# Value projection by tiles on three weight pieces, and routing tables and gathers ahead of the last shared tiles, in a conv/attention/MoE trunk

### What is the reference?

```python
def moe_ffn(x, ...):                      # 64 experts, top 8, hidden 256
    scores = sigmoid(xt @ router_w)
    _, idx = top_k(scores + router_bias, 8)
    gate = take(scores, idx); gate = gate / sum(gate) * 2.5
    # tokens sorted by expert, each expert's list padded to blocks of 128 rows
    def expert_block(tok, e):
        h = silu(xt[tok] @ w_gate[e]) * (xt[tok] @ w_up[e])
        return h @ w_down[e]
    routed = segment_sum(expert_blocks * row_gate, row_tok)
    shared = (silu(xt @ sw_gate) * (xt @ sw_up)) @ sw_down
    return routed + shared
# layer 0: x = ln(a*x + conv_module(x)); x = ln(a*x + moe_ffn(x))
# layer 1: kv = x @ w_kv; x = ln(a*x + attention(x, kv)); x = ln(a*x + moe_ffn(x))
```

### Which lines change?

The value projection takes tile 0 to 3 one after another on the first three pieces, then the other pieces as before; the first three pieces are split before the norm. In each MoE the table products stand before the last shared tile's gate/up product, the first two gathers before its hidden product on GpSimd; expert 0's weights lie in slots 3, 4, 5 and are split among the shared tiles; TensorE's first expert product stands before the second block's transpose; the etab transfers are issued before the last two acc stores. The gather always names 128 rows, without the reads that chose 48 to 128. WL0 and WL1 change places.

```diff
-        WL = (WL0, WL1)
+        WL = (WL1, WL0)
...
-            slot = (i if i < n_first else i - n_first) % SLOTS
-            if key == ("sd", 1):
-                slot = 2
+            slot = (i if i < n_first else i - n_first + 2) % SLOTS
...
SyncE:
-                            load(slot, slot // 3)
+                            load(slot, 1 - slot // 3)
                     if used is s_mix[l]:
                         store_acc(0)
                         store_acc(1)
+                        sp.wait_ge(s_tab, 2 * l + 2)
+                        (etab stored, erow loaded)
                 store_acc(2)
                 store_acc(3)
-                (etab stored, erow loaded)
...
-                        load(3 * s + c, e)
+                        load(3 - 3 * s + c, e)
...
-                    load(3 * s + 2, e)
+                    load(5 - 3 * s, e)
GpSimd:
-                for n in range(NT):
+                for n in range(NT - 1):
+                    shared_hidden(n)
...
                 def gather(b, s):
-                    slots = some_slots(b)
                     pool.tensor_copy(IDXG[:, s:s + 1], IDX[:, bass.ds(b, 1)]).then_inc(s_ic[l], 1)
...
-                    def rows(r):
-                        pool.indirect_dma_start(XG[0:r, s, :], None, xrows,
-                                                bass.IndirectOffsetOnAxis(IDXG[0:r, s:s + 1], axis=0),
-                                                bounds_check=T - 1, oob_is_err=False).then_inc(s_ga[l][s], 16)
-
-                    by_size(slots, rows)
+                    pool.indirect_dma_start(XG[:, s, :], None, xrows, bass.IndirectOffsetOnAxis(IDXG[:, s:s + 1], axis=0),
+                                            bounds_check=T - 1, oob_is_err=False).then_inc(s_ga[l][s], 16)
...
                 gather(0, 0)
                 gather(1, 1)
+                shared_hidden(NT - 1)
ScalarE:
+                shared_gate_up(2)
+                shared_down(1)
+                act.wait_ge(s_tab, 2 * l + 2)
+                weights_high(0, 0, 0)
+                shared_gate_up(3)
+                shared_down(2)
+                shared_down(3)
+                act.wait_ge(s_ax[1], 2 * l + 2)
+                act.wait_ge(s_xr[l], 16 * NT)
+                rows_high(0, 0)
+                weights_high(1, 1, 0)
                 silu(0, 0)
+                rows_high(1, 1)
...
-            norm_round(1)
-            for j in range(PIECES - 1):
+            for j in range(PIECES):
                 piece_high(j)
+            norm_round(1)
VectorE:
+                dve.wait_ge(s_sgu[l], NT)
+                weights_low(0, 0)
+                add_shared(2)
+                add_shared(3)
+                dve.wait_ge(s_ax[1], 2 * l + 2)
+                dve.wait_ge(s_xr[l], 16 * NT)
+                rows_low(0, 0)
+                weights_low(1, 1)
                 hidden(0, 0)
+                rows_low(1, 1)
...
-            norm_round(1)
-            for j in range(PIECES - 1):
+            for j in range(PIECES):
                 piece_low(j)
+            norm_round(1)
TensorE:
-                sh_gate_up(3)
                 for n in range(NT):
                     pe.wait_ge(s_pj[l], n + 1)
                     (8 table products)
+                sh_gate_up(3)
                 sh_down(2)
                 sh_down(3)
...
                 rows_T(0, 0, 0)
+                gate_up(0, 0)
                 rows_T(1, 1, 0)
-                gate_up(0, 0)
...
-            for n in range(NT):
-                x_T(2 * NT + n)
-            pe.wait_ge(s_xta, 3 * NT)
-            pe.wait_ge(s_xtv, 3 * NT)
-            for j in range(n_v):
+            x_T(2 * NT)
+            x_T(2 * NT + 1)
+            for n in range(NT):
+                pe.wait_ge(s_xta, 2 * NT + n + 1)
+                pe.wait_ge(s_xtv, 2 * NT + n + 1)
+                for j in range(PIECES):
+                    if n == 0:
+                        pe.wait_ge(s_pl, j + 1)
+                    last = v_part(j, n)
+                    if n == NT - 1:
+                        last.then_inc(s_v, 1)
+                if n + 2 < NT:
+                    x_T(2 * NT + n + 2)
+            for j in range(PIECES, n_v):
```

More of the change, by code:

```diff
@@ L381, in moe @@
                         store_acc(1)
+                        sp.wait_ge(s_tab, 2 * l + 2)
+                        sp.dma_start(etab[l].rearrange("(a b) -> a b", b=1), etmp[:, 1:2]).then_inc(s_et, 16)
+                        sp.wait_ge(s_et, 16 * (l + 1))
+                        sp.dma_start(erow[:, E:NB], etab[l:l + 1, :]).then_inc(s_er, 16)
                 store_acc(2)
                 store_acc(3)
[L384 to L387, removed]
                 sp.wait_ge(s_er, 16 * (l + 1))
@@ L530, in moe, with shared_hidden @@
                 link(pool.memset(XG[:, 0:2, :], 0.0))
-                for n in range(NT):
+                def shared_hidden(n):
                     pool.wait_ge(s_ssl[l], 2 * n + 2)
@@ L656, in moe @@
                 A(SC, PS[:, 0, 0:256].rearrange("p (n e) -> p n e", n=NT), ACT.Sigmoid).then_inc(s_sc, 1)
[L657 to L680, removed]
+                def shared_gate_up(n):
+                    act.wait_ge(s_sgu[l], n + 1)
+                    if n >= 2:
+                        act.wait_ge(s_sh[l], n - 1)
+                    A(SLs[:, n % 2, :], PS[:, 4 + n % 2, 0:F], ACT.Silu).then_inc(s_ssl[l], 1)
+                    A(UPs[:, n % 2, :], PS[:, 4 + n % 2, F:2 * F], ACT.Copy).then_inc(s_ssl[l], 1)
@@ new lines, in shared_down @@
+                def shared_down(m):
+                    act.wait_ge(s_sht[l], m + 1)
+                    if m >= 2:
+                        act.wait_ge(s_sy[l], 2 * (m - 1))
+                    A(HTs[:, m % 2, :], PS[:, 6, 0:F], ACT.Copy).then_inc(s_she[l], 1)
+                    for h in range(2):
+                        act.wait_ge(s_sy[l], 2 * m + h + 1)
+                        if m >= 2 and h == 0:
+                            act.wait_ge(s_ax[0], 2 * l + m - 1)
+                        A(YS[:, m % 2, h * 512:(h + 1) * 512], PS[:, 7 if h == 0 else 3, :], ACT.Copy).then_inc(s_sye[l], 1)
@@ L688, in weights_high @@
                     for c in range(2):
-                        act.wait_ge(s_mw[l][3 * s + c], it * 16 + 16)
-                        A(WH[:, s, c, :], W[:, 3 * s + c, :], ACT.Copy).then_inc(s_wh[l], 1)
+                        act.wait_ge(s_mw[l][3 - 3 * s + c], it * 16 + 16)
+                        A(WH[:, s, c, :], W[:, 3 - 3 * s + c, :], ACT.Copy).then_inc(s_wh[l], 1)
                 def silu(b, s):
@@ L709, in step @@
                     out_low(b, s)
-                for s in range(2):
-                    rows_high(s, s)
-                    weights_high(s, s, 0)
+                shared_gate_up(0)
+                shared_gate_up(1)
+                shared_down(0)
+                shared_gate_up(2)
+                shared_down(1)
+                act.wait_ge(s_tab, 2 * l + 2)
+                n = act.value_load(extra[0:1, 0:1], min_val=0, max_val=OVER // 2) + E // 2
+                weights_high(0, 0, 0)
[6 more added lines that the diff above has]
+                weights_high(1, 1, 0)
                 silu(0, 0)
+                rows_high(1, 1)
                 step(0, 0, 0, True)
@@ L772, in piece_high @@
                 A(PH[:, j % PIECES, :], RAW[:, j % PIECES, :], ACT.Copy).then_inc(s_ph, 1)
-            for j in range(PIECES - 1):
+            for j in range(PIECES):
                 piece_high(j)
+            norm_round(1)
             for j in range(n_v):
-                piece_high(j + PIECES - 1)
+                if j >= 1:
+                    piece_high(j + PIECES - 1)
                 if j % 4 == 3:
@@ L974, in moe, with add_shared @@
                 dve.wait_ge(s_tab, 2 * l + 2)
-                for m in (2, 3):
+                n = dve.value_load(extra[0:1, 0:1], min_val=0, max_val=OVER // 2) + E // 2
+                def add_shared(m):
                     dve.wait_ge(s_sye[l], 2 * m + 2)
@@ L979, in moe @@
                                            ALU.mult, ALU.add).then_inc(s_ax[1], 1)
-                n = dve.value_load(extra[0:1, 0:1], min_val=0, max_val=OVER // 2) + E // 2
-                dve.wait_ge(s_ax[1], 2 * l + 2)
-                dve.wait_ge(s_xr[l], 16 * NT)
                 def rows_low(b, s):
@@ L993, in weights_low @@
                         dve.wait_ge(s_wh[l], b * 2 + 1 + c)
-                        v.tensor_tensor(WL[s][:, c, :], W[:, 3 * s + c, :], WH[:, s, c, :].bitcast(F32),
+                        v.tensor_tensor(WL[s][:, c, :], W[:, 3 - 3 * s + c, :], WH[:, s, c, :].bitcast(F32),
                                         ALU.subtract).then_inc(s_wl[l], 1)
@@ L1022, in step @@
                     out_high(b, s)
-                for s in range(2):
-                    rows_low(s, s)
-                    weights_low(s, s)
+                dve.wait_ge(s_sgu[l], NT)
[6 more added lines that the diff above has]
+                weights_low(1, 1)
```

(35 more changed lines are left out.)

### What does the profiler show before the change?

The page is one execution under the profiler, slowest core; times in us unless marked ns, Lnnn a source line. Parts: engine busy times, 40 slices in busy tenths (PEclk is TensorE's granted clock), DMA queues, the critical chain, the costliest instruction groups (busy, mean ns, idle before and its releaser), DMA issues.

```text
span 2564.8 us, 35605 instructions
## 1 busy us (share of the span) xinstructions
PE 2316.4 (90%) x9437; PEld 1623.7 (63%) x9437; DVE 1611.3 (63%) x1745; ACT 1069.0 (42%) x1207; POOL 744.0 (29%) x690
## 2 busy tenths in 40 slices
PE   8848979999999999959999999797999999999994
PEld 4313556666666666649988888455666666666663
DVE  5773566666666666542377887536666666666665
ACT  3442135545555555422243333112455455555552
POOL 4760124434334433300000000003344343433332
PEclk9968889999999999979999999889999999999997
DMA  6210359999999999743322223033999999999994
GB/s 209 66 33 0 123 201 344 349 332 348 344 347 351 322 360 346 242 126 93 90 75 74 80 85 117 9 115 128 345 352 356 329 350 346 350 349 338 349 334 134
DMA packets 189297, 592.57 MB, mean 231 GB/s; under 512 B 18781, under 2 KB 88453, under 8 KB 153908
## 3 DMA queue, kind: packets, MB, share of 16 engines
q1 hardware_dynamic: 165140, 517.92, 56.1%
q0 software_dynamic: 24096, 73.88, 12.3%
HBM read 547.11 MB, written 51.38 MB: 233 GB/s over the span
## 4 chain that ended last, share of the span: by engine, by line
DMA 32%; PE 32%; POOLq 12%; issue 10%; DVE 4%; POOL 3%; ACT 1%; SPq 0%; DVEq 0%; ACTq 0%
DMA acc<-BIG,IDXS 29%; PE PS L1452 10%; POOLq L545 10%; PE PS L1436 5%; PE PS L1234 4%; PE PS L1268 2%; DMA BIG<-xrows,IDXG 2%; PE PS L1343 2%; PE PS L1364 1%; POOL IDXG L571 1%; PE PS L1465 1%; PE PS L1490 1%; POOL IDXS L585 1%; PE PS L1287 1%; PE PS L1477 1%
## 5 line engine op out<-in xcount | busy, mean ns | idle before, releaser
L994 DVE TENSOR_TENSOR WL<-W,WH 128x2048 fp32r<-128x2048 f32 x276 | 620.3, 2289 | 190.5 <-ACT WH L690 190.5
L690 ACT ACTIVATE WH<-W 128x2048 fp32r<-128x2048 f32 x276 | 512.4, 1907 | 6.7 <-DMA W<-in_exp_w_gate 4.2
L1364 PE MATMUL PS<-W,BIG 128*128 128x512 f32 x1104 | 502.8, 599 | 2.0 <-DVE BIG L1006 2.0
L1343 PE MATMUL PS<-WH,XH 128*128 128x512 f32 x1104 | 444.7, 403 | 0.7 <-DVE XL L987 0.7
L1343 PE MATMUL PS<-WH,XL 128*128 128x512 f32 x1104 | 433.0, 392 | 0.0
L1343 PE MATMUL PS<-WL,XH 128*128 128x512 f32 x1104 | 431.0, 390 | 0.0
L594 POOL DMA_INDIRECT acc<-BIG,IDXS x138 | 326.2, 2364 | 334.0 <-issue 309.1
L1364 PEld LDWEIGHTS PS<-W,BIG 128*128 128x128 f32 x1104 | 201.7, 193 | 204.4 <-issue 201.8
L987 DVE TENSOR_TENSOR XL<-PS,XH 128x1024 fp32r<-128x1024 f32 x138 | 169.0, 1225 | 129.6 <-ACT XH L684 129.6
L1343 PEld LDWEIGHTS PS<-WH,XL 128*128 128x128 f32 x1104 | 208.0, 188 | 45.5
L1343 PEld LDWEIGHTS PS<-WL,XH 128*128 128x128 f32 x1104 | 208.9, 189 | 39.5
(11 more groups left out here) (233 smaller groups left out, 2988.9 us busy)
## 6 DMA issues: line engine op xcount, KB each, us to landing
W<-in_exp_w_gate SPq DMA_DIRECT2D x138, 1024.0 KB, 6.8
W<-in_exp_w_up SPq DMA_DIRECT2D x138, 1024.0 KB, 8.7
W<-in_exp_w_down SPq DMA_DIRECT2D x138, 1024.0 KB, 7.9
RAW<-in_w_kv SPq DMA_DIRECT2D x48, 512.0 KB, 3.7
RAW<-in_attn_w_q SPq DMA_DIRECT2D x24, 512.0 KB, 3.7
W<-in_conv_w_in SPq DMA_DIRECT2D x8, 1024.0 KB, 11.4
acc<-BIG SPq DMA_DIRECT2D x9, 512.0 KB, 3.7
W<-in_conv_w_out SPq DMA_DIRECT2D x4, 1024.0 KB, 6.5
```

What stands on the lines that cost most here:

```text
L690: A(WH[:, s, c, :], W[:, 3 * s + c, :], ACT.Copy).then_inc(s_wh[l], 1)
L994: v.tensor_tensor(WL[s][:, c, :], W[:, 3 * s + c, :], WH[:, s, c, :].bitcast(F32), ALU.subtract).then_inc(s_wl[l], 1)
L1343: last = mm(PS[:, 3 + s, :].rearrange("p (a b) -> p a b", a=2), a, w, start=(k == 0 and i == 0), stop=(k == KT - 1 and i == 2))
L1364: last = mm(PS[:, 5 + h, :], HTm[:, s, k * P:(k + 1) * P], wd[:, k, h * 512:(h + 1) * 512], start=(k == 0), stop=(k == 1))
```

### How fast was the old version?

| | |
|---|---|
| median of 3 runs | 2566.35 us (2561.06 to 2572.14) |
| the profiled execution | 2566.5 us, span 2564.8 us |
| mean granted TensorE clock | 0.957 |
| PE busy | 2316.4 us (90%) |
| DVE, ACT, POOL busy | 1611.3, 1069.0, 744.0 us |
| software DMA queue (gathers, scatters) | 24096 packets, 73.88 MB |
| all DMA | 592.57 MB, mean 231 GB/s |

### What was expected?

The prediction took the kernel as bound in its two expert loops (about 1,480 of 2,566 us), TensorE almost without gaps and DMA always busy. Savings of 10 + 3 + 6 = 19 us gave 2547 us, range 2515 to 2575.

### Did it help?

The kernel now needs 1.1% less time.

| | before | after |
|---|---|---|
| median | 2568.46 us (2559.35 to 2585.74, 8 runs) | 2542.85 us (2522.72 to 2559.95, 8 runs) |
| ratio | | 0.9886, 95% interval 0.9841 to 0.9931 |
| profiled execution | 2566.5 us, span 2564.8 | 2522.7 us, span 2521.0 |
| packets, MB of the gather and scatter queue | 24096, 73.88 | 31920, 73.91 |

The account below looks back on a forecast made before the run.

Parts of the forecast that it names:

- the start of the experts: Up to each layer's first expert product: 6 us saved in layer 0, about 2 in layer 1, 1 more in each; 10 us.
- the value projection: Value products after the norm: three weight pieces come before the norm, first tile ready near 1125, last near 1140; 3 us saved.
- the expert loops: Both layers' loops over expert blocks: earlier gathers cut TensorE's 81.1 us wait for gathered rows; 6 us counted.
- a gather issued about 2 us sooner in each block: Expert blocks: without four slot reads and branches each gather is issued perhaps 2 us earlier, taking most of the 81.1 us wait.
- the DMA engines are full: Both layers' block loops: DMA engines busy all the time, a reason to count only 6 us of gain there.
- the scatters wait for each other: Both layers' block loops: each scatter waits for another, a further reason to count only 6 us of gain there.
- The descriptors of skipped rows: Gathers: about 57 extra per block cost 0.25 us in each of 138 blocks, 35 us: 2588 us; slower by over 0.5%: 0.15.
- table 1.7 us earlier: Layer 0, before the first expert product: the routing table is ready 1.7 us sooner, first piece of the count to about 357.
- VectorE's pause of 1.69 us: Routing table: VectorE builds the one-hot tiles without pause except for 1.69 us, so the table gains little.
- the norm wait about 10 us for them: Before the value products: the three weight pieces land about 10 us after the norm could start.

### Why was the prediction right in its sum and wrong in its terms?

The forecast was 2547 us, 19 us under the 2566 us of before (10 us from the start of the experts, 3 from the value projection, 6 from the expert loops); measured were 2542.85 us against 2568.46 us, a ratio of 0.9886 (0.9841 to 0.9931). The main cause is one part of the change: each of the 138 row gathers lost four register reads of slots, and the branches on them, from GpSimd's queue. With that part alone put into the kernel before, the time was 2548.16 us, ratio 0.9886 (0.9847 to 0.9925), and 0.9916 by the medians of all runs; with that part alone taken out of the changed kernel, 2574.9 us, ratio 1.0007 (0.9979 to 1.0035). With the reads alone put back ahead of the gathers, without branches, it was 2566.29 us, ratio 0.9981 (0.9947 to 1.0016): the reads, and neither the branches nor the number of rows, make up nearly all of it.

**The loops: 6 us foreseen, about 23 us found.** The forecast took the mechanism rightly (a gather issued about 2 us sooner in each block, so that TensorE stops waiting for rows) but put its size too low. Measured, the gather follows the scatter by 3.7 instead of 5.1 us on average, TensorE's wait for rows fell from 81.1 to 26.6 us, and in the profiled executions the loops lost 26.1 and 15.3 us of 730.8 and 750.7. In the medians about 23 us are left for them, an estimate: the 25.6 us less the 3.2 us that the pair of traces shows for the value projection. The forecast kept it small for two reasons that the runs do not bear out. First, the forecast held "the DMA engines are full" against it. Their busy share was 1.0 before and after, yet in windows of 100 us in layer 0 with a share of 0.98 or more they moved 339 to 349 GB/s before and 348 to 373 after (the last window of the loop after stood at 0.90 and 317): a busy share of 1.0 says that something is always under way, not that no more could be moved. Second, it counted only the wait in front of the transposes as gain, and held against it that the scatters wait for each other. That wait shrank as well: GpSimd's queue was 12% of the chain that ended last, its issue time 10% and the landings of scatters 29%, and they are 1%, 4% and 9% after; the scatter starts 1.8 instead of 3.0 us behind the copy of its product.

**The descriptors of skipped rows: no cost found.** The forecast's strongest reason for a slower kernel, 2588 us, was that rows that the gather now names and then skips put 57 more descriptors per block on the DMA queues, at 35 us in all. Their number came as said: 31920 packets against 24096, 7824 more, 57 for each of 138 gathers. But the queue's packets took 12.4% of the 16 engines' 2521 us where they had taken 12.3% of 2565, no more time in all, and the kernel before with 128 rows always named, and without the reads, had the whole gain, ratio 0.9886.

**The start of the experts: 10 us foreseen, none found.** The forecast had the first expert product at 357 us in layer 0 and 2 to 3 us sooner in layer 1. It came 1.7 us sooner in layer 0 (361.1 instead of 362.8 us) and, counted from the start of the shared expert, 1.6 us later in layer 1. The step that failed first is "table 1.7 us earlier": it took VectorE's pause of 1.69 us in building the routing table for one that would vanish if the table products stood earlier. They did start earlier, at 323.67 instead of 326.66 us, but the shared tile's product that used to run right before them now came behind, so TensorE had been idle for 4.20 us, and the first 16 products took 5.37 us instead of 2.61. VectorE paused 1.79 us, and the indices were ready at 340.56 instead of 340.79 us. The windows of the changed kernel show the clock (columns: window, us, busy us of TensorE, its weight loads, VectorE, ScalarE, GpSimd, granted clock, DMA share, GB/s):

```profile
323.70:326.30 2.60, 2.60 (x8) 2.60 (x9) 2.57 (x3) 0.00 (x0) 0.00 (x0) 0.50 0.50 202
```

and those of the kernel before:

```profile
319.80:326.60 6.80, 6.80 (x17) 2.97 (x17) 6.73 (x6) 0.60 (x1) 2.97 (x1) 1.00 0.19 77
326.70:329.30 2.60, 2.60 (x18) 2.60 (x17) 0.88 (x3) 0.66 (x2) 0.76 (x1) 1.00 0.55 161
```

After the gap the granted clock is 0.50, 1.2 GHz, where before it was 1.00, 2.4 GHz, with TensorE busy right up to the table products. The Trainium skill (TensorE: Matmul & The Clock Gate, Part 1: The HAM clock gate) says the same of an array that has been idle, that it runs at 1.2 GHz; the trace agrees, by 0.50 and the doubled duration (5.37 instead of 2.61 us). Behind the table then came what had been moved there: 6.88 us of the last shared tile, two down products of 3.71 us with idle times of 0.81 and 0.74 us ahead of them, 1.72 us idle, a transpose of 1.17 and splitting of 1.03 and 1.24 us, so that the first expert product started at 361.06 us. The forecast had named the pieces and came out 4 us short: 1.4 us of it is the table's, and 1.72 us the idle time between the last down product and the transpose, which its list does not have. In layer 1 the table was ready 0.5 us sooner, and 21.4 us passed from its last product to the first expert product, where it had been 19.3 us before, with the wait of 5.83 us for the gather in it. Moving the shared tile behind the table only moved the idle time. With the new gather alone, in the old order, the first expert product came at 359.5 us in layer 0 and 74.4 us behind the shared expert's start in layer 1, no later than in the whole change (361.1 and 76.5 us).

**The value projection: 3 us foreseen, 3.2 us found.** Three weight pieces are now split before the norm, and the forecast had the norm wait about 10 us for them, the first tile ready early all the same, and 3 us left. In the traces the norm's first instruction comes 20.9 us behind the start of the last expert product (1086.74 - 1065.8) where it had come 10.2 us behind it (1103.8 - 1093.6), so 10.7 us later; the first value product comes 5.2 us sooner; and the value products last 2.0 us longer, with the first three pieces' products now taken between the norm's steps and the fourth piece landing only at 1115.6 us; which of these makes them longer was not tried. 5.2 - 2.0 = 3.2 us. This is read from one pair of traces; it is too small for the timed runs, and the kernel without the new gather, which has it, shows no gain beyond its interval.

So the sum was near by luck: one term was 10 us too high and another some 17 us too low.

**What limits GpSimd's queue.** Putting the same four reads behind the gather's issue instead of ahead of it made the kernel 4.3% slower than the kernel before (2683.59 us): eight reads in a row took 5.9 us, GpSimd's round from scatter to scatter grew to 11.6 us on average, where a block of the changed kernel takes 10.4, and GpSimd alone set the pace. Two reads behind gave 2562.37 us (ratio 0.9943), two ahead 2537.82 us (0.9896). Four reads ahead put the gather back by only about 1.7 us behind the scatter's start (5.4 instead of 3.7 us), since part of them runs while the scatter's instruction does; behind the gather four take 2.9 us in a row. How much of the gain comes from the gather's earlier issue and how much from the scatter's stays open.

### What carries over to other kernels?

Count the register reads and branches on the queue that issues indirect DMAs: here a read took about 0.7 us in a row of eight, eight of them stood in a block of 10.7 us, and taking four away was worth 1.1%, where reordering the work at the stage's start was worth nothing that could be measured. Do not take a DMA busy share of 1.0 for a wall; ask what waits, and whether its transfer could be issued sooner. Where a product is moved out from in front of another, look at what TensorE's clock does in the gap that it leaves.

### What did the runs show of the hardware?

- A read of one value from SBUF into a register on GpSimd's queue takes 0.63 to 0.83 us from start to start in a row of eight (5.9 us in all), although each is shown as only 0.29 to 0.49 us long.
- Rows that the bounds check of an indirect gather skips still make packets: 57 more rows named per gather gave 7824 more packets in 138 gathers. The queue's bytes stayed (73.88 and 73.91 MB), but the reads of HBM rose from 547.11 to 579.16 MB, by 32.05 MB, which is 7824 times 4096 bytes.
- A gather's instruction on GpSimd lasted 1.01 us in the median before and 2.23 after, and its landing came 7.4 and 9.5 us behind its issue; TensorE's wait fell all the same, since the gathers were issued still further ahead of their use (110 of 136 before the preceding block's transposes had ended, where it had been 7). The Trainium skill (Perfetto Trace Analysis, DMA Instruction — SWDGE (GPSIMD)) says that the shown end of such an instruction is the end of descriptor writing and not of the transfer; the trace agrees: the instruction is shown as 1.01 us long and its rows land 7.4 us behind its issue.
- The transfers of the expert weights (gate, up, down) took longer after (median 7.6, 9.0 and 9.0 us from issue to landing, before 6.8, 8.7 and 7.9) while more was moved per second.
